# The samples' group norm factor kept in PSUM, and its product one slot sooner

### What does this kernel compute?

```python
y, new_h = ssd_scan(xs, dt, a, bm, cm, ssm_h, chunk)
y = y + ssm_d[:, None] * xs
y = y.reshape(bsz, L, SSM_DIM) * jax.nn.silu(z)
y = rmsnorm(y.reshape(bsz, L, SSM_GROUPS, SSM_DIM // SSM_GROUPS), 1.0).reshape(bsz, L, SSM_DIM) * ssm_norm_g
branch_ssm = y @ w_ssm_out
```

### Which lines change?

ScalarE writes both the Ln and the Exp into `ps[2][:, 0:64]` in place of the SBUF tile `rs_s`, which goes. VectorE reads the factor there. The next step's matmul (`S` 4) waits for VectorE's product `yn_s` in place of ScalarE's Ln. ScalarE's wait for the product of the group before goes. The product stands at the end of slot 1 of unit 3 in VectorE's order, in place of the end of slot 2.

```diff
-    rs_s = sb("rs_s", [128, 64], F32, pb)
...
-                "yt": (dve_done, ("t1_s", g)), "ms": (act_done, ("rsl", g))}[k]
+                "yt": (dve_done, ("t1_s", g)), "ms": (dve_done, ("yn_s", g))}[k]
...
                 elif k == "ms":
                     e.wait_ge(*pe_done["ms", "s", g, 0])
-                    if g:
-                        e.wait_ge(*dve_done["yn_s", g - 1])
-                    e.activation(out=rs_s, in_=ps[2][:, 0:64], func=AF.Ln, bias=epsb, scale=1.0 / 256.0).then_inc(*act_done.up("rsl", g))
+                    e.activation(out=ps[2][:, 0:64], in_=ps[2][:, 0:64], func=AF.Ln, bias=epsb, scale=1.0 / 256.0).then_inc(*act_done.up("rsl", g))
                     e.wait_ge(*act_done["rsl", g])
-                    e.activation(out=rs_s, in_=rs_s, func=AF.Exp, scale=-0.5).then_inc(*act_done.up("rs_s", g))
+                    e.activation(out=ps[2][:, 0:64], in_=ps[2][:, 0:64], func=AF.Exp, scale=-0.5).then_inc(*act_done.up("rs_s", g))
...
-                    ins = e.scalar_tensor_tensor(out=yn_s[:, 2 * g + j, :], in0=yg_s[:, j, :], scalar=prm[:, col:col + 1], in1=rs_s,
+                    ins = e.scalar_tensor_tensor(out=yn_s[:, 2 * g + j, :], in0=yg_s[:, j, :], scalar=prm[:, col:col + 1], in1=ps[2][:, 0:64],
                                                  op0=ALU.mult, op1=ALU.mult)
...
-                    if 0 <= n < 32 and (n % 4, s) == (3, 2):
+                    if 0 <= n < 32 and (n % 4, s) == (3, 1):
                         ynorm_s(n // 4)
```

### Where does the old version spend its time?

The page is one execution under the profiler, slowest core; times in us unless marked ns, Lnnn a source line. Parts: engine busy times, 40 slices in busy tenths (PEclk is TensorE's granted clock), DMA queues, the critical chain, the costliest instruction groups (busy, mean ns, idle before and its releaser), DMA issues.

```text
span 1569.3 us, 29200 instructions; the slowest of 8 cores (1548.5 to 1569.3 us)
## 1 busy us (share of the span) xinstructions
PE 1370.4 (87%) x8604; PEld 674.8 (43%) x8604; DVE 789.7 (50%) x1544; ACT 758.4 (48%) x1516; POOL 572.9 (37%) x606
## 2 busy tenths in 40 slices
PE   5587888885999999999999999999959999999795
PEld 2343444444544444444444444444424444444342
DVE  1252676965225757576676757567661111111144
ACT  1341553564556676777667767676651111111143
POOL 1010332400226556554655556455630002222245
PEclk9798899985779999999999999999969999999998
DMA  9838546404022615244262524334237123122256
GB/s 287 226 43 155 104 75 147 82 1 125 24 48 44 152 37 125 67 99 114 68 146 49 132 49 110 91 82 104 49 99 241 28 46 95 23 38 41 52 175 216
DMA packets 125519, 152.63 MB, mean 97 GB/s; under 512 B 29374, under 2 KB 105406, under 8 KB 121242
## 3 DMA queue, kind: packets, MB, share of 16 engines
q1 hardware_dynamic: 112410, 104.70, 22.3%
q0 software_dynamic: 12960, 46.08, 18.4%
HBM read 155.76 MB, written 43.95 MB: 127 GB/s over the span
## 4 chain that ended last, share of the span: by engine, by line
PE 66%; DVE 7%; issue 6%; DMA 6%; ACT 6%; POOL 5%; SPq 2%; DVEq 0%; POOLq 0%; ACTq 0%
PE ps L637 17%; PE ps L799 11%; PE ps L801 7%; PE ps L633 5%; PE ps L490 5%; PE ps L831 4%; DMA xt<-xp 3%; DMA ud<-ust 2%; PE ps L558 2%; PE ps L670 2%; POOL Dg L1592 1%; POOL yg L1722 1%; PE ps L445 1%; PE ps L740 1%; DVE bst L1201 1%
## 5 line engine op out<-in xcount | busy, mean ns | idle before, releaser
L637 PE MATMUL ps<-hT,rb 128*128 128x512 bf16 x1536 | 371.2, 386 | 24.4 <-ACT xact L965 15.5
L637 PEld LDWEIGHTS ps<-hT,rb 128*128 128x128 bf16 x1536 | 137.5, 98 | 217.2 <-issue 92.0
L1096 ACT ACTIVATE sgc<-ps 128x512 f32<-128x512 f32 (+1 forms) x80 | 40.9, 522 | 257.8 <-PE ps L801 257.0
L490 PE MATMUL ps<-wv,hT 128*128 128x512 bf16 (+1 forms) x544 | 128.3, 398 | 14.7 <-DVE ust L1172 14.7
L633 PE MATMUL ps<-xpad,Dg 128*128 128x512 bf16 x512 | 124.5, 387 | 4.8 <-POOL xpad L1600 3.4
L801 PE MATMUL ps<-hT,rb 128*128 128x512 bf16 (+1 forms) x640 | 128.3, 344 | 0.0
L1611 POOL TENSOR_TENSOR Hd<-HT,dt_all 128x256 f32<-128x256 f32 x128 | 87.7, 685 | 102.3 <-DVE HT L1341 101.9
L1337 DVE TENSOR_TENSOR ytmp<-ps,dt_all 128x256 f32<-128x256 f32 x128 | 54.1, 422 | 138.6 <-PE ps L687 135.7
L1717 POOL TENSOR_TENSOR xdtd<-xdt,dt_all 128x1024 bf16<-128x1024 bf16 x32 | 60.8, 1900 | 171.9 <-DVE xdt L1459 171.9
L799 PE MATMUL ps<-yn,rb 128*128 128x512 bf16 x512 | 115.7, 379 | 7.3 <-DVE sgc L1480 5.9
L1329 DVE SCALAR_TENSOR_TENSOR MT<-ps,cbm 128x512 bf16<-128x512 f32 x128 | 87.8, 687 | 53.0 <-ACT ps L975 46.9
(11 more groups left out here) (255 smaller groups left out, 2530.5 us busy)
## 6 DMA issues: line engine op xcount, KB each, us to landing
h0f<-st_h SPq DMA_DIRECT2D x64, 256.0 KB, 3.8
o_hs<-h0f SPq DMA_DIRECT2D x64, 256.0 KB, 2.8
wa<-w_ada SPq DMA_DIRECT2D x12, 1024.0 KB, 16.1
rb<-w_wg POOLq DMA_DIRECT2D x8, 1536.0 KB, 12.4
xt<-xp SPq DMA_DIRECT2D x16, 512.0 KB, 20.3
h0T<-st_hT POOLq DMA_DIRECT2D x32, 256.0 KB, 4.8
ynd<-ynst SPq DMA_DIRECT2D x32, 256.0 KB, 2.2
yn<-ynd SPq DMA_DIRECT2D x4, 2048.0 KB, 20.5
```

The source lines that it names most:

```text
L490: ins = e.matmul(ps[2 * (n % 2) + j][0:np_, :], lhsT=hT[:, kc, a:a + np_], rhs=w[:, j, kc, :], start=(kc == 0), stop=(kc == 7))
L637: ins = e.matmul(bank, lhsT=w[:, kc, c0_:c0_ + 128], rhs=hT[:, kc, blk(s)], start=(kc == 0), stop=(kc == 7))
```

### How fast was the old version?

| | before |
|---|---|
| median of 2 runs | 1569.12 us (1568.73 to 1569.52) |
| profiled execution, its time | 1571.1 us |
| span of its slowest core | 1569.3 us |
| spans of its 8 cores | 1548.5 to 1569.3 us |
| PE busy | 1370.4 us (87%) |
| DVE busy | 789.7 us (50%) |
| ACT busy | 758.4 us (48%) |
| POOL busy | 572.9 us (37%) |
| granted TensorE clock, slowest core | 0.937 |

### What did the forecast say?

TensorE was taken to bound the stage. From 1569.1 us, 8.2 us of waits gained less 3.2 us for the new wait gave 5.0 us off; some 2 us for slower matmuls made it 1562 us, range 1554 to 1569 us.

### Did it help?

Change in run time: -0.51%.

The changed kernel took 1563.01 us (median of 11 runs) beside 1570.98 us (median of 10) of the kernel before on the same chip. The ratio is 0.9949 with a 95% interval of 0.9937 to 0.9961, which is 8.0 us faster (6.1 to 9.9 us).

A forecast was written before the change was run, and what follows sets the result against it.

The forecast's parts named there:

- The main cause: VectorE's pair of samples' norm products: 4.97 us behind GpSimd, expected to run freely in about 0.5 us with one PSUM operand.
- TensorE loses only little by VectorE's delay.: In each group VectorE wins about 4.4 us, but TensorE's waits from the delay are only 1.03 us.
- 1.03 us of waits: TensorE's waits per group: 0.18 us for `ytok`, 0.50 us for `Bm`, 0.35 us for `HT`; 8.2 us over eight groups.
- slower steps behind `ytok`: TensorE's slower `py` and `pst` matmuls behind `ytok`: some 2 us more gained in all.
- The 0.50 us for `Bm` go with VectorE's delay.: TensorE's 0.50 us wait per group for `Bm` was counted among its losses by VectorE's delay.
- The new wait costs 0.4 us a group.: TensorE's state product must wait for the norm's product, from 703.29 to near 703.7; 3.2 us lost in all.
- The net: TensorE's gain per group, waits and slower steps less the new wait: 0.88 us.
- Part of VectorE's gain passes to `ynst`.: The prompts' product on VectorE, both operands in SBUF, will meet the same GpSimd stretch; no size given.
- A PSUM operand might still wait for GpSimd.: TensorE's state product would stand 5.9 us a group, less 1.03 us: about 1608 us; slower by over 2% had chance 0.03.
- The sum: Whole kernel: 5.0 us off 1569.1 us plus some 2 us more gained, 1562 us.

### Why was the prediction right?

**The main cause.** The second operand's move to PSUM takes the samples' product out from behind GpSimd. Before, the pair took 4.97 us in the group looked at and ended with GpSimd's `h0f`; with the change it takes 0.47 us. With the operand alone put back into SBUF the kernel took 1605.88 us beside 1560.18 us before (ratio 1.0298). With the operand in PSUM, the product only one instruction sooner than before and no new wait (the factor's value left out), it took 1553.03 us beside 1560.18 us (ratio 0.9955), the same within the intervals as the 0.9949 of the change. And where GpSimd had nothing to do, in the last group of the kernel with the operand put back, the pair took 0.47 us with both tensor operands in SBUF. The Trainium skill, "SBUF — State Buffer", section "Who interferes with whom", says that a VectorE instruction with two SBUF inputs contends with a GpSimd instruction that reads SBUF and that one with at most one SBUF input, outside the two-port modes, doesn't. The traces agree with both: 4.97 us and 0.47 us.

**"TensorE loses only little by VectorE's delay."** Right in kind, and the reason that 4.5 us a group of VectorE's time became about 0.9 us of TensorE's: TensorE worked on for most of the stall. But the loss was mis-sized. The prediction counted 1.03 us of waits and, as an unproved 2 us over all groups, slower steps behind `ytok`, together 1.28 us a group. From the long matmul that waits for `xact` to the one behind the last state product, TensorE took 5.08 us in place of 6.81, a gain of 1.73 us. From start to start of the matmuls, the three waits had put them off by 1.33 us (0.35 for `ytok`, 0.56 for `Bm`, 0.42 for `HT`), more than the idle 1.03 us, and the steps right behind `ytok` and `Bm` by 0.30 and 0.12 us.

**"The 0.50 us for `Bm` go with VectorE's delay."** Too simple, although the wait did go. `Bm` is the masked operand that GpSimd makes for the samples' state product. Before, GpSimd's `Hd` ahead of it did stand 1.09 us for VectorE. With that delay gone and no new wait for TensorE, TensorE came earlier too and still waited 0.53 us for `Bm`. GpSimd's `Hd` then took 1.10 us in place of 0.60, as a `ynst` product of VectorE was waiting for the end of the GpSimd instruction ahead of it and got in; without those 0.50 us nearly nothing of the wait would be left (an estimate). That kernel gained 0.95 us a group. In the changed kernel the wait is gone because TensorE comes 0.82 us later.

**"The new wait costs 0.4 us a group."** Mis-sized. The wait in the trace is 0.64 us: the product ended at 699.52 and the matmul started at 699.91, and those 0.39 us between the two (0.36 to 0.45 us in the eight groups) were left out of the sum. From the long matmul before it to the one behind it TensorE took 2.97 us in place of 2.15, a loss of 0.82 us, and the prediction's 0.4 and the missing 0.39 make up nearly all of it.

**The net.** It was 0.91 us in that group and 0.87 us on the mean of five, where the prediction had 0.88 us. That it fits so well is luck: the gain was put 0.45 us too small and the cost 0.42 us too small. The cost matters: when the wait was made 0.57 us longer, by putting the product behind the masked product `MT`, the gain fell from 8.0 to 3.3 us.

**"Part of VectorE's gain passes to `ynst`."** Right: that pair grew from 1.51 to 2.85 us in the group shown. It cost TensorE nothing there, as behind it TensorE has no wait for VectorE in that group. It did cost GpSimd 0.5 us on one `Hd` in each of the first seven groups (1.11 us in place of 0.60), and in the kernel without the new wait those 0.5 us are about the length of TensorE's wait for `Bm`.

**"A PSUM operand might still wait for GpSimd."** It doesn't: all 16 products lie between 276 and 277 ns, and those of the first seven groups ran beside GpSimd's `Dg`. The price given for this case was 4.87 us a group, about 39 us. With the operand back in SBUF and the product in front of TensorE it was 6.65 us a group and 46 us. The wait was 6.30 us and not 5.9, and the lower clock behind it, which cost another 1.7 us a group, was not in the forecast.

**The sum.** 1562 us forecast, 1563.01 us measured; 7 us were to be gained and 8.0 were. The prediction counted eight equal groups. The traces place 6.4 us in seven groups and 0.2 us in the last; the remaining 1.4 us lie within the interval and aren't placed.

The slot is no source of gain by itself. With it alone, the operand still in SBUF, the kernel took 1599.12 us beside 1560.70 us (ratio 1.0240), for the product then met GpSimd's run sooner and the pair lasted 6.12 us. It is needed because the factor now holds the bank that the next state product writes.

### What carries over to other kernels?

When a tiny VectorE instruction has a duration ten times its normal one, look at what GpSimd does at its end. If it ends with a GpSimd instruction and both its tensor operands are in SBUF, try one of them in PSUM. The bank is then held until VectorE has read it, so place the instruction where the next writer of the bank waits least; here a place later by one instruction cost more than half of the gain. Then count the gain on the engine that bounds the stage: here 4.5 us on VectorE were 0.9 us on TensorE, because TensorE had worked on through most of the stall and because the held bank cost it 0.82 us.

### What did the runs show of the hardware?

A VectorE instruction with two SBUF operands can stand through several GpSimd instructions that follow each other at once, and not only through the one that runs when it comes: in the kernel before it stood through `Hd`, `yg` and two `h0f`, 4.7 us. It doesn't always: in the last group there each product of the pair stood through one of them only (1.30 and 1.07 us). It got in at a memset of GpSimd (704.38, with the slot moved alone), and in the changed kernel a `ynst` product got in between `h0f` and `Hd` in each of the first seven groups, where GpSimd then lost 0.5 us. The Trainium skill, "SBUF — State Buffer", section "Who interferes with whom", says that a VectorE instruction with two SBUF inputs doesn't contend with a GpSimd instruction which only writes SBUF; the trace agrees at the memset. Why VectorE wins in one place and GpSimd in another stays open.

A long stop of TensorE costs more than its length. Windows of the kernel with the operand put back (stretch in us, its length, busy time of PE, PEld, DVE, ACT, POOL, granted clock, DMA share, GB/s):

```profile
701.00:703.30 2.30, 2.13 (x11) 0.79 (x9) 2.30 (x6) 1.00 (x3) 2.30 (x3) 1.00 0.55 85
703.30:709.60 6.30, 0.01 (x1) 0.05 (x1) 6.30 (x3) 0.60 (x1) 5.80 (x7) 0.82 1.04 218
709.60:713.60 4.00, 4.00 (x10) 1.36 (x11) 0.88 (x2) 0.58 (x1) 0.00 (x0) 0.50 0.01 0
```

After 6.3 us without matmuls the granted clock was 0.50, which is 1.2 of 2.4 GHz, and eight matmuls took 3.60 us in place of 1.90. In the kernels before and after, whose waits in this stretch are under 0.7 us each, it stayed at 1.00.
